# Opening and first projections of a two-layer RWKV/attention block: the first token-shift mix on VectorE and ScalarE, first weights split in the opening, six modulation blocks moved

**Trace summary.** One profiled execution on the slowest core, in us unless ns is written; L12 is line 12 of the kernel. 1 busy time (PEld: TensorE's weight loads), 2 busy tenths in 40 slices (PEclk: granted clock), 3 DMA queues, 4 the chain that ended last, 5 costly groups with the idle time before them and its releaser, 6 DMA issues. The chain is left out here.

```text
span 2415.8 us, 60959 instructions
## 1 busy us (share of the span) xinstructions
PE 2135.2 (88%) x26707; PEld 1752.6 (73%) x26707; DVE 1101.0 (46%) x1515; ACT 865.8 (36%) x1426; POOL 474.2 (20%) x339
## 2 busy tenths in 40 slices
PE   5898997778778887769899999999897978999998
PEld 4586686667767776658788888888764547888887
DVE  3733334666777767532422222222467534333333
ACT  3223223565556655421423112221333533431331
POOL 0312221654566545301000000001120001000000
PEclk8798998799999899989899999999898998999999
DMA  9665754001110010041222212221120012333332
GB/s 315 181 202 179 220 176 134 21 10 30 32 32 20 19 30 11 10 156 44 62 61 64 72 51 65 61 74 48 54 60 2 1 36 69 98 107 90 97 100 83
DMA packets 262115, 191.80 MB, mean 79 GB/s; under 512 B 11898, under 2 KB 252420, under 8 KB 261380
## 3 DMA queue, kind: packets, MB, share of 16 engines
q1 hardware_dynamic: 261892, 188.45, 25.8%
HBM read 170.60 MB, written 17.83 MB: 78 GB/s over the span
## 5 line engine op out<-in xcount | busy, mean ns | idle before, releaser
L520 DVE TENSOR_TENSOR ffn_lo<-ffn_raw,ffn_hi 128x1024 fp32r<-128x1024 f32 (+1 forms) x120 | 159.8, 1332 | 548.2 <-ACT ffn_hi L515 548.2
L527 PE MATMUL banks<-operand_hi,ffn_hi 128*128 128x512 f32 (+1 forms) x1056 | 377.5, 358 | 15.3 <-DVE operand_lo L486 12.2
L528 PE MATMUL banks<-operand_lo,ffn_hi 128*128 128x512 f32 (+1 forms) x1056 | 377.9, 358 | 0.0
L529 PE MATMUL banks<-operand_hi,ffn_lo 128*128 128x512 f32 (+1 forms) x1056 | 375.2, 355 | 0.0
L515 ACT CAST ffn_hi<-ffn_raw 128x1024 fp32r<-128x1024 f32 (+1 forms) x120 | 136.3, 1136 | 509.0 <-PE banks L529 508.2
L1835 POOL TENSOR_TENSOR lvl<-sc_b,level_mask 128x512 f32<-128x512 f32 x144 | 196.4, 1380 | 199.0 <-DVE sc_b L1589 116.3
L527 PEld LDWEIGHTS banks<-operand_hi,ffn_hi 128*128 128x128 f32 x1056 | 200.7, 190 | 47.0 <-DVE operand_lo L486 12.8
L529 PEld LDWEIGHTS banks<-operand_hi,ffn_lo 128*128 128x128 f32 x1056 | 199.9, 189 | 30.0
L528 PEld LDWEIGHTS banks<-operand_lo,ffn_hi 128*128 128x128 f32 x1056 | 200.6, 190 | 27.8
L528 PE MATMUL banks<-ffn_g_lo,ffn_hi 128*128 128x512 f32 (+1 forms) x528 | 188.0, 356 | 0.0
L527 PE MATMUL banks<-ffn_g_hi,ffn_hi 128*128 128x512 f32 (+1 forms) x528 | 187.4, 355 | 0.0
(11 more groups left out here) (256 smaller groups left out, 4672.2 us busy)
## 6 DMA issues: line engine op xcount, KB each, us to landing
mod_raw<-in_mod_w SPq DMA_DIRECT2D x96, 512.0 KB, 6.3
ffn_raw<-in_ff_w SPq DMA_DIRECT2D x88, 512.0 KB, 3.9
ffn_raw<-in_ff_w SPq DMA_DIRECT2D x32, 704.0 KB, 4.7
proj_raw<-in_rw_wr SPq DMA_DIRECT2D x8, 512.0 KB, 5.0
proj_raw<-in_rw_wk SPq DMA_DIRECT2D x8, 512.0 KB, 4.9
proj_raw<-in_rw_wv SPq DMA_DIRECT2D x8, 512.0 KB, 5.6
rwkv_out_raw<-in_rw_wo SPq DMA_DIRECT2D x8, 512.0 KB, 4.3
qk_w_raw<-in_at_wq SPq DMA_DIRECT2D x8, 512.0 KB, 4.1
```

Of the source, the lines that this page charges most:

```text
L520: signal(eng, eng.tensor_tensor(self.lo[s][:, 0:k_tiles, :], self.raw[s][:, 0:k_tiles, :], self.hi[s][:, 0:k_tiles, :].bitcast(F32), ALU.s ...
L527: pe.matmul(out, w[0], x[0], start=first, stop=False)
L528: pe.matmul(out, w[0], x[1], start=False, stop=False)
L529: return pe.matmul(out, w[1], x[0], start=False, stop=last)
```

**Starting point.**

- median of 3 runs: 2418.0 us (2408.87 to 2420.28)
- profiled execution, its own time: 2417.57 us
- its span: 2415.8 us
- TensorE matmul busy: 2135.2 us (88%)
- VectorE / ScalarE / GpSimd busy: 1101.0 / 865.8 / 474.2 us
- 60 to 90 us: TensorE busy, granted clock: 21.5 of 30 us, 0.50
- 92 to 98 us: granted clock: 0.99
- 98 to 102 us: granted clock: 0.61
- 102 to 106 us: granted clock: 0.96
- 110 to 150 us: TensorE busy, granted clock: 40 of 40 us, 1.00
- 512 KB loads of `ffn_raw`, issue to landing: 3.9 us median

**Computes.**

```python
# every layer: modulation vectors from the two conditions, RMS norm with scale and shift, a token mixer, a SwiGLU FFN
mod_lat = jnp.einsum('bd,lde->lbe', jax.nn.silu(c), mod_w) + mod_b[:, None, :]     # 2 layers x 6 x 1024 outputs, K = 1024
mod_ctx = jnp.einsum('d,lde->le', jax.nn.silu(c_ctx), mod_w) + mod_b
a_lat = rms_norm(h_lat, norm_mix[i]) * (1.0 + sc_m) + sh_m                         # 512 latent tokens
a_ctx = rms_norm(h_ctx, norm_mix[i]) * (1.0 + csc_m) + csh_m                       # 256 context tokens
# layer 0, RWKV-7: six mixes of a token with its neighbours, three large and three small projections
xx = 0.5 * (prev + nxt) - h
xr, xw, xk, xv, xa = (h + xx * mu[i] for i in range(5))
r, k, v = xr @ wr, xk @ wk, xv @ wv                                                # 768 x 1024 @ 1024 x 1024
hidden_w, hidden_a, hidden_g = tanh(xw @ w1), xa @ a1, sigmoid((h + xx * mu[5]) @ g1)
```

**Change tried.** Only the first 8 modulation blocks are made in the opening; two more (`AHEAD = 2`) stand in the first mix, and units 0 to 5 have two blocks each where they had one. The ring of three buffers is as before. The opening loads the weights of units 0 and 1, splits those of unit 0, and no longer waits for the spill; the first writer of the memory that the spilled tokens took waits instead. The first mix is computed in another form: a (1 - mu) + (prev + next) (mu / 2), the first term on ScalarE, the sum and the product-add on VectorE, and its rest on VectorE too instead of GpSimd. The shifted difference for later mixes is finished in the second mix.

```diff
-MOD_EARLY = 10
+MOD_EARLY = 8
@@ opening, sync engine
+                for s in range(2):
+                    w.load(sp, s, s, d["rw_wr"][0].rearrange("(k p) e -> p k e", p=P)[:, :, s * P:(s + 1) * P])
                 sp.wait_ge(raw_copied, 2 * CT)
                 sp.dma_start(spilled, h[:]).then_inc(c.spilled, 16)
-                sp.wait_ge(c.spilled, 16)
@@ opening, TensorE
-                mods.multiply(pe, 8)
-                modulate(9)
-                mods.turn(pe, 9)
@@ opening, VectorE
+                first_mu = c.par[:, PMU:PMU + CT]
+                v.tensor_scalar(c.lead[:, 0], first_mu, -1.0, 1.0, ALU.mult, ALU.add).then_inc(less, 1)
+                v.tensor_scalar(c.lead[:, 1], first_mu, 0.5, None, ALU.mult).then_inc(less, 1)
...
                 for k in range(CT):
+                    if k == 4:
+                        w.subtract(dve, 0, 0, CT)
...
-                for n in (8, 9):
-                    mods.store(dve, n)
@@ opening, ScalarE
-                for n in (8, 9):
-                    mods.copy(act, n)
+                    if k == 2:
+                        w.round(act, 0, 0, 0, CT)
@@ rwkv_inputs
-        AHEAD = 6
+        AHEAD = 2
...
-            counts = [4 if n % (CT + 1) == CT else 1 for n in range(UNITS - 1)] + [0]
+            counts = [4 if n % (CT + 1) == CT else 2 if n < 6 else 1 for n in range(UNITS - 1)] + [0]
...
-            E.split(Unit(0))
+            E.lead(0)
             for k in range(CT):
+                if k + 1 < CT:
+                    E.lead(k + 1)
                 E.mix(0, k, k % 2)
...
-                Sp().load(Unit(0))
-                Sp().load(Unit(1))
@@ rwkv_inputs, VectorE
+                    def lead(self, k):
+
+                        v.tensor_tensor(xx[:, k, :], a[:, k, 0:PAD], a[:, k, 2:PAD + 2], ALU.add).then_inc(shifted, 1)
+                        dve.wait_ge(shifted, k + 1)
+                        dve.wait_ge(opened, k + 1)
+                        v.scalar_tensor_tensor(full[k % 2][:], xx[:, k, :], c.lead[:, 1, k:k + 1], full[k % 2][:], ALU.mult, ALU.add)\
+                            .then_inc(mixed, 1)
+
                     def shift(self, k):
 
-                        v.tensor_tensor(xx[:, k, :], a[:, k, 0:PAD], a[:, k, 2:PAD + 2], ALU.add).then_inc(shifted, 1)
-                        dve.wait_ge(shifted, 2 * k + 1)
-                        v.scalar_tensor_tensor(xx[:, k, :], xx[:, k, :], 0.5, a[:, k, 1:PAD + 1], ALU.mult, ALU.subtract)\
-                            .then_inc(shifted, 1)
-                        dve.wait_ge(shifted, 2 * k + 2)
+                        signal(dve, v.scalar_tensor_tensor(xx[:, k, :], xx[:, k, :], 0.5, a[:, k, 1:PAD + 1], ALU.mult, ALU.subtract),
+                               shifted, CT + k + 1)
...
                         if q == 0:
+                            dve.wait_ge(mix_rounded, k + 1)
+                            v.tensor_tensor(column(mix_lo[0], k), full[s][:], column(mix_hi[0], k).bitcast(F32), ALU.subtract)\
+                                .then_inc(mix_rest, 1)
+                            return
+                        if q == 1:
                             self.shift(k)
@@ rwkv_inputs, ScalarE
+                    def lead(self, k):
+                        need(act, mix_rest, k - 1)
+                        act.activation(full[k % 2][:], a[:, k, 1:PAD + 1], ACT.Identity, scale=c.lead[:, 0, k:k + 1]).then_inc(opened, 1)
+
                     def mix(self, q, k, s):
                         m = CT * q + k
+                        if q == 1 and isinstance(k, int) and k == 0:
+                            act.wait_ge(c.spilled, 16)
@@ rwkv_inputs, GpSimd
                     def mix(self, q, k, s):
+                        if q == 0:
+                            return
```

More of the change, by code:

```diff
@@ L190, in gain, with opening @@
                                         c.par[:, base + 8 * l:base + 8 * l + 8], ALU.add, ALU.mult)
-def opening(c, d, a, spilled):
+def opening(c, d, a, spilled, w):
     nc = c.nc
@@ L200, in opening @@
         rows = [sb(f"par_rows{n}", [P, P]) for n in range(3)]
-        xt, xs, h = sb("xt", [P, T, D]), sb("x_scaled", [P, T, D]), sb("x_channels", [P, CT, TOK])
+        xt, xs = sb("xt", [P, T, D]), sb("x_scaled", [P, T, D])
         squares, std = sb("x_squares", [P, T]), sb("x_std", [P, T])
         mods = Modulation(c, ctx, d, "mod0", 8)
+        h = sb("x_channels", [P, CT, TOK])
         rows_loaded, first_loaded = [sem(f"par_loaded{n}") for n in range(3)], sem("ident_loaded")
@@ L529, in three_passes, with rwkv_inputs @@
     return pe.matmul(out, w[1], x[0], start=False, stop=last)
-def rwkv_inputs(c, d, a, xx, hidden, full, dram):
+def rwkv_inputs(c, d, a, xx, hidden, full, dram, w):
     nc = c.nc
@@ L541, in rwkv_inputs @@
         sem = lambda n: ctx.enter_context(nc.semaphore(n))
-        w = SplitWeights(c, ctx, "proj", CT, 3 * (CT + 1), (15, 14))
         mods = Modulation(c, ctx, d, "mod1", 3)
@@ L545, in rwkv_inputs @@
         gains = sem("norm_gains")
-        mix_hi = [sb(f"mix_hi{s}", [P, CT, PAD], F32R) for s in range(2)]
-        mix_lo = [sb(f"mix_lo{s}", [P, CT, PAD], F32R) for s in range(2)]
         out = [sb(f"proj_out{s}", [P, TOK]) for s in range(2)]
-        shifted, mixed, mix_rounded, mix_rest = (sem(n) for n in ("shifted", "mixed", "mix_rounded", "mix_rest"))
+        mix_hi, mix_lo = zip(*((sb(f"mix_hi{s}", [P, CT, PAD], F32R), sb(f"mix_lo{s}", [P, CT, PAD], F32R)) for s in range(2)))
+        opened, shifted, mixed, mix_rounded, mix_rest = (sem(n) for n in (
+            "mix_opened", "shifted", "mixed", "mix_rounded", "mix_rest"))
         small_copied = sem("hidden_copied")
@@ L619, in nothing @@
                 pass
-            load = split = mix = product = finish = finish_small = mod = mod_load = nothing
+            load = split = lead = mix = product = finish = finish_small = mod = mod_load = nothing
         def column(t, k):
@@ L2569, in backbone @@
         c.par, c.mod, c.gain = c.sb("par", [P, NPAR]), c.sb("mod", [P, 2, 48, 2]), c.sb("gain", [P, 2, 2, 2, CT])
+        c.lead = c.sb("first_mix", [P, 2, CT])
         c.cond, c.eps = c.sb("cond", [P, CT, 32]), c.sb("eps", [P, 2])
@@ L2588, in backbone @@
             with nc.sbuf_tensor("shifted", [P, CT, PAD], F32) as xx, nc.sbuf_tensor("normed", [P, CT, PAD + 2], F32) as a:
-                opening(c, d, a, spill)
-                rwkv_inputs(c, d, a, xx, hidden, full, rkv_dram)
+                with ExitStack() as inputs:
+                    w = SplitWeights(c, inputs, "proj", CT, 3 * (CT + 1), (15, 14))
+                    opening(c, d, a, spill, w)
+                    rwkv_inputs(c, d, a, xx, hidden, full, rkv_dram, w)
             recurrence(c, d, rkv_dram, hidden, full)
```

**Predicted.** The end was taken as set by spill and weight load, then the first mix, then TensorE. 21 us won against 25 us lost (23 in six units, 2 for clock) gave 4 us slower: 2422 us, range 2402 to 2437 us.

**After the run.** The edit cost 0.79% of the run time.

| | before | after |
|---|---|---|
| median of 6 runs | 2416.8 us (2408.9 to 2420.3) | 2436.0 us (2429.7 to 2443.1) |
| profiled execution, its span | 2415.8 us | 2432.7 us |

The ratio is 1.0079, with a 95% interval of 1.0058 to 1.0100: slower by about 19 us.

What follows compares the result with a forecast made beforehand.

Steps and rivals of the forecast that it cites:

- gain up to the end of unit 0: Opening and first mix: mix starts about 51.4 us, last GpSimd rest at 98.4 us becomes one near 77.5 us; 21 us won.
- moved matmuls in six units: Units 0 to 5, where TensorE is the limit: six modulation blocks no longer hidden, 1.6 us each, 10 us in all.
- wait for the fourth piece: Units 0 to 5: fourth piece's load waits for the first piece's multiplication; with the matmuls, 23 us lost together.
- half clock behind the wait: Units 0 to 5: short idle stretches may lower the granted clock, up to 2 us a unit; counted 2 us in all.
- Start of the mix: First mix: with spill landing and weight load off the path, it starts at about 51.4 us instead of 60.5 us.
- Pace of the mix: First mix: three VectorE steps, 3.1 us a tile instead of about 4.6 us; last rest near 77.5 us.
- The way to the other side: Units 0 to 5: fourth piece lands within 3 us, units cost only 10 to 12 us of matmuls, kernel 2408 us.

**Why the prediction was right about the mechanism and short by 14 us.**

The main cause of the slowdown: units 0 to 5 make two modulation blocks each, four pieces through a ring of three buffers, and the fourth piece's load starts only when the first has been multiplied. TensorE stood idle for 1.8 to 2.5 us in each unit, and in five of the six it ran a part of the next product at 1.2 GHz. With a fourth buffer for that piece alone, nothing else changed, the kernel went from 1.0079 to 0.9972 of the time before: 26 us, more than the 19 us that the change had cost.

The kernel took 2436.0 us where 2422 us were forecast; the direction and the mechanism were right, the measured time is at the upper edge of the stated range (2402 to 2437 us). A loss of more than 0.5%, which came, had been given a chance of 0.27, less than a difference within 0.5% (0.49). The balance, by the copies of units 0 and 6 in the traces:

| term | forecast, us | measured, us | measured by |
|---|---|---|---|
| gain up to the end of unit 0 | 21 | 18.2 | 100.5 to 82.2 us |
| moved matmuls in six units | 10 | 10.7 | kernel with a fourth buffer: 71.8 us from unit 0 to 6, against 61.1 before |
| wait for the fourth piece | 13 | 15.5 | three buffers, but 8 matmuls that nobody reads in each wait: 87.3 against 71.8 us |
| half clock behind the wait | 2 | 10.4 | changed kernel against that one: 97.8 against 87.3 us |
| net | 4 slower | 18.4 slower at unit 6, 19 in the runs | |

- **Start of the mix.** The forecast was that without the spill's landing and the weight load on the path it would start at 51.4 us; it started at 50.5 us. Right.
- **Pace of the mix.** Forecast: three VectorE steps, 3.1 us a tile, last rest at 77.5 us. In its even part a tile took 3.03 us, for instance from 72.85 to 75.88 us, and the last rest ended at 78.8 us. Right in kind; that the end was missed by only 1.3 us is in part luck. Eight tiles of 3.1 us from 51.4 us end at 76.2 us, so the forecast held 1.3 us that it did not explain, and the start was 0.9 us early; against these stand 3.25 us that VectorE lost in the third tile, which were not foreseen. There ScalarE's order has the copy of the first modulation row, whose weights TensorE could multiply only from 55.5 us on, ahead of the term that VectorE needed. In the timeline of ScalarE of the changed kernel:

```profile
58.16 0.37 ACT L175 COPY mod_row<-banks 128x256 f32<-128x256 f32 x1 [4.73 <-PE banks L156]
58.43 0.94 ACT L779 ACTIVATE mix_full<-normed,first_mix 128x769 f32<-128x769 f32 x1
```

- **Why GpSimd's absence helps.** Before, the middle VectorE step took 0.96 us alone and 2.2 to 2.6 us while GpSimd worked: one such step starts at 64.56 us, GpSimd's at 64.53 us takes 1.81 us, and VectorE's ends 0.82 us behind it. The Trainium skill, page "SBUF — State Buffer", section "Who interferes with whom", says that the port pair which the two share is an exclusive lock, and that a VectorE instruction with two inputs in SBUF contends for it with a GpSimd instruction that reads SBUF. By that rule VectorE waits GpSimd's step out and then does its own, and this trace agrees to about 0.15 us (0.82 against 0.96 us). In the timelines of VectorE and of GpSimd of the kernel before:

```profile
63.57 0.96 DVE L718 TENSOR_TENSOR shifted<-normed 128x769 f32<-128x769 f32 x1
64.56 2.60 DVE L720 SCALAR_TENSOR_TENSOR shifted<-shifted,normed 128x769 f32<-128x769 f32 x1
...
64.53 1.81 POOL L796 TENSOR_TENSOR mix_lo<-mix_full,mix_hi 128x769 fp32r<-128x769 f32 x1 [64.08 <-ACT mix_hi L769]
```

- **The rest of the gain.** The prediction took the time won at the last rest for the gain. But product 0 did not end with the rest: it ended 1.8 us behind the wait's end before and 3.2 us behind the last rest now, as TensorE was still in the tile before the last and ran both at 1.2 GHz (their 128x512 matmuls took 0.63 us each, where those from 69.2 us on took 0.39 us; granted clock 0.62 from 68 to 82 us). With the later rest this makes 18.2 us out of 21. And it holds only with the blocks out of the mix: with all blocks where they had been and the rest of the change kept, product 0 ended at 95.4 us and the kernel took 0.9985 of the time before (0.9958 to 1.0013).
- **Moved matmuls.** 1.6 us a block were forecast from the steady units. A second block in a unit costs 2.0 us (12.05 against 10.04 us), as TensorE also waits 0.37 us ahead of it, for the store of the block before. Right in size, though partly by luck: six such blocks are 12 us, and the sum is only 10.7 us because in the kernel before one of the six, the one behind the last wait of the mix, was 0.9 us longer than the others, and with the fourth buffer the same one was 0.5 us shorter than the others.
- **The fourth piece.** The forecast of its delay was taken from the four blocks behind a small product, where this piece came 4.2 us after the first piece had been multiplied. It now came 3.9 us after it in unit 0 and 4.3 to 4.6 us in units 1 to 5; the whole term was 15.5 us against 13. The way to the other side that the prediction named, a load that lands in 3 us, did not occur: in unit 0, issued at 82.67 us, the piece was multiplied at 86.41 us, with a store and another load issued about a microsecond behind it. The Trainium skill, page "DMA: Bandwidth & Descriptors", section "Anatomy of one DMA", fits about 2.0 us fixed and 436 GB/s for loads from GpSimd's queue; by that an estimate for 512 KB is 3.2 us, and the 3.7 us from issue to multiplication of this load of the sync engine lie above it.
- **The step that failed: the clock.** The prediction saw that such a wait might cost up to 2 us a unit and then counted 2 us for all six, where 10.4 us were measured. It happened in five of the six units. Behind the 1.83 us wait of unit 0 the clock stayed full; with the waits of 2.25 to 2.52 us in units 1 to 5 a part of the next product ran at 1.2 GHz: 3.6 us of it behind unit 1's blocks (granted clock 0.53), the 5.6 us from 117.2 us on behind unit 2's (0.50). With most of the wait filled by matmuls that nobody reads (2.05 us of them, 0.18 to 0.46 us of it left) the granted clock was 1.00, and the kernel took 1.0044 of the time before instead of 1.0079, with the fourth piece as late as in the changed kernel. This is the 8 us of the miss that the forecast had the numbers for: the trace of before has such a wait (1.98 us) with a granted clock of 0.61 over the 4 us behind it.

Not shown: how much of the 18.2 us is the early start and how much the mix without GpSimd; no run had one without the other. The 18.2 us stand on one trace of each kernel: with the fourth buffer the first norm tile started at 45.0 us, not at 42.7 us as in the changed kernel, though the code up to there is the same. Between the last gain vector of the projections and the first norm behind the recurrence the profiled executions differ by up to 9 us (747.0 to 756.0 us), in code that no kernel here changed, which is why the balance is taken at unit 6 and the totals from medians.

**What to carry to other kernels.**

When work with its own loads moves into a stretch where the matrix engine is the limit, count the buffers per turn, not the bytes: one piece more per turn than the ring holds puts a whole load latency (here 3.9 us and more from the release to the matmul, 1.8 to 2.5 us of it with TensorE idle) on the path each time, although the queues stand empty at another point of every turn. Price a recurring wait of TensorE of some 2 us as the wait plus the slow stretch behind it: here 15.5 us of waiting brought 10.4 us at half the clock. And moving work out of a stretch pays only if the stretch that takes it has the buffers for it: the whole change was 19 us slower with three buffers and 7 us faster with four.

**What the runs showed of the hardware.**

- Five waits of 2.25 to 2.52 us, each behind a product at 2.4 GHz and a few small matmuls, came with 3 to 6 us at 1.2 GHz; waits of 0.37 us, and the 0.18 to 0.46 us that were left where the wait was filled with 8 matmuls, never did (granted clock 1.00 over units 0 to 5). The length of a wait alone does not decide it: behind 1.83 us at 86.4 us the clock stayed at 1.00, and behind 1.73 us in the mix, at 71.8 us, a 128x512 matmul took 0.63 us where it had taken 0.39 us before.
- Matmuls of the identity by itself, float32, 128x128, took 0.24 us each (16 in 3.84 us), and each stands as two instructions in the trace.
